# A hybrid residual block on eight cores: products of the rounded weights first, those of the lower part last

## Chip, cores and metric

One Trainium2 chip, 8 cores, one program on all of them, each core with its own 128 of the 1024 tokens. The metric is the device time in microseconds of the slowest core.

## The reference

Input `x` is 1024 tokens by 1024 channels, `mem` 256 by 1024; all is float32.

```python
u = rmsnorm(x, norm_g)
b_a, c_a, x_a, z_a, val, gate, z_b, q, z_x, g_a, g_b, g_x = split(u @ w_in)     # 12 blocks of 1024 columns
y_a = (silu(z_a) * b_a * causal_dwconv3(c_a * x_a)) @ w_out_a
y_b = (silu(z_b) * silu(layernorm(causal_dwconv31(val * sigmoid(gate)) + bias))) @ w_out_b
k, v = split(rmsnorm(mem, mem_norm_g) @ w_kv)
y_x = (silu(z_x) * softmax(q k^T / 16) v) @ w_out_x                              # 4 heads of 256
x = x + (sigmoid(g_a) * y_a + sigmoid(g_b) * y_b + sigmoid(g_x) * y_x) @ w_o
out = rmsnorm(x, final_g)
```

## The kernel before

The weights come as a stream of 72 chunks of 128 x 2048 numbers (1 MB), numbered 0 to 71 in the order `CHUNK_ORDER`. 64 of them (all but `out_a` and `out_x`) are **split** so that float32 products can be made of faster ones. ScalarE rounds a chunk to `w_hi` (L532, semaphore `hi_done`), VectorE subtracts to get the lower part `w_lo` (L770, `lo_done`), and TensorE adds three products: high by high, high by low and low by high. The activations (`u_hi`, `u_lo`, side by side in `u_parts`; `mem_hi`, `mem_lo`; `merged_hi` and so on) are split in the same way. The eight unsplit chunks are multiplied in float32 as loaded (L1081).

Every engine works through a list written out by hand, in order. The semaphores tie the lists:

- SyncE issues the loads (L462). `raw` has 4 slots, and two more later on. A slot is free when VectorE has done `w_lo` of the split chunk in it, or TensorE the unsplit one. SyncE issues in chunk order, so one slot that is late holds up all loads behind it.
- ScalarE rounds up to three chunks ahead, into 4 slots of `w_hi`; a slot is free when TensorE is done with its chunk (`chunk_done`). Between them it copies results out of PSUM and makes tap products of the 31-tap convolution (L518).
- VectorE makes `w_lo` up to two or three chunks ahead. Between them it does the normalisations, `mem_lo` (in `mem_rest`, L787), sums of PSUM halves, tap sums, and the layer norm.
- TensorE waits once for each chunk, for `lo_done`, and then takes all its products. `rows_product` (L1056) has activations as the stationary operand and 512 weight columns moving: 12 products a chunk. `pair_chunk` (L1092), for `gate`, `val`, `c_a`, `x_a`, has the weights stationary: for each of 16 blocks, one product with `w_hi` on both halves of `u_parts` (L1107, 316 or 260 columns) and one with `w_lo` on `u_hi` (L1109, 158 or 130). `key_tile` (L1113) has 48 products of 256 columns, `last_tile` (L1135) 24.

The start of the list is `gate` and `val` in turns (chunks 0 to 7), with the transposes of `mem` (`turn_mem`) around chunk 7. These wait for the scaled `mem_rows` (VectorE, L829) and for `mem_lo`; then come `g_a` (8 to 11), `k`, `v` (12 to 19), `c_a` and `x_a` (20 to 27), and so on to `out_b` (64 to 67) and `o` (68 to 71). `out_b` needs `y_b_lo`, the end of VectorE's chain through the layer norm. In the first chunk the waits are finer: each half of its weights has semaphores of its own, and `first_parts_ready` (L1166) waits for `u_lo_done` along the way.

Of the kernel before, what the change touches and what calls it, by code (L numbers as in the profile page):

```python
# [15 lines left out]
P = 128  # L16
D = 1024
S = 1024
MEM = 256
KB = D // P  # L20
# [16 lines left out]
COLS = 512  # L37
TILE_BLOCKS = COLS // P
CHUNK_KB = KB // 2
CHUNK = CHUNK_KB * COLS  # L40
QUARTER = COLS // 2
PAIR = 2
# [39 lines left out]
SPLIT_AT = {c: m for m, c in enumerate(SPLIT_CHUNKS)}  # L82
# [63 lines left out]
def build(nc, x_own, x_halo, mem, weights, params, norm_g, mem_norm_g, final_g, out):  # L146
# [3 lines left out]
    with ctx:  # L150
        place = [(nc.sbuf_base + 31) // 32 * 32]

        def sbuf(name, shape, dtype=F32, at=None):
            size = int(np.prod(shape[1:])) * 4
            offset = place[0] if at is None else at
            if at is None:
                place[0] += (size + 31) // 32 * 32
            return nc.alloc_sbuf_tensor_at(name, shape, dtype, offset=offset)
# [4 lines left out]
        def region(size):  # L163
            at = place[0]
            place[0] += size
            return at
# [6 lines left out]
        w_lo = sbuf("w_lo", [P, SPLIT_SLOTS, CHUNK], F32R)  # L173
# [10 lines left out]
        u_hi = u_parts[:, :, 0:WIN]  # L184
# [8 lines left out]
        at = region(4 * block_bytes + 128)  # L193
        xn_own = sbuf("xn_own", [P, D], at=at)
        xn_halo = sbuf("xn_halo", [P, D], at=at + block_bytes)
        mem_hi = sbuf("mem_hi", [P, KB, MEM], F32R, at=at)
        mem_lo = sbuf("mem_lo", [P, KB, MEM], F32R, at=at + 2 * block_bytes)
# [13 lines left out]
        at = region(6 * block_bytes)  # L211
# [16 lines left out]
        at = region(8 * block_bytes)  # L228
# [11 lines left out]
        merged_hi = sbuf("merged_hi", [P, KB, TOK], F32R, at=at + 4 * block_bytes)  # L240
        merged_lo = sbuf("merged_lo", [P, KB, TOK], F32R, at=at + 5 * block_bytes)
# [25 lines left out]
        main = ctx.enter_context(nc.psum_tensor("main", [P, 6, COLS], F32))  # L267
# [4 lines left out]
        bank = {("g_a", 0): 4, ("g_a", 1): 5, ("k", 0): 0, ("k", 1): 2, ("v", 0): 4, ("v", 1): 0,  # L272
                ("z_a", 0): 2, ("z_a", 1): 3, ("b_a", 0): 4, ("b_a", 1): 5, ("z_b", 0): 2, ("z_b", 1): 3,
                ("q", 0): 4, ("q", 1): 5, ("z_x", 0): 2, ("z_x", 1): 3, ("out_a", 0): 4, ("out_a", 1): 5,
                ("g_x", 0): 2, ("g_x", 1): 3, ("g_b", 0): 4, ("g_b", 1): 5, ("out_x", 0): 2, ("out_x", 1): 3,
                ("out_b", 0): 4, ("out_b", 1): 5, ("o", 0): 2, ("o", 1): 3}

        def one_bank(kind, n):
            return main[:, bank[kind, n], :]

        def last_quarter(q):

            return one_bank(*(("o", 1) if q else ("out_b", 0)))[:, 0:QUARTER]
# [4 lines left out]
        def pair_banks(kind, j):  # L288

            turn_of = 2 * j + {"gate": 0, "val": 1, "c_a": 1, "x_a": 2}[kind]  # L290
            return slice(turn_of % 3 * 2, turn_of % 3 * 2 + 2)
# [32 lines left out]
        def sem(name):  # L324
            return ctx.enter_context(nc.semaphore(name))
# [3 lines left out]
        first_half_hi = sem("first_half_hi")  # L329
        first_half_lo = sem("first_half_lo")  # L330
        hi_done = sem("hi_done")
        lo_done = sem("lo_done")
# [715 lines left out]
        def _(pe):  # L1048
            own = slice(HALO, WIN)

            def parts(c, k, cols):

                at = slice(k * COLS + cols.start, k * COLS + cols.stop)
                return w_hi[:, SPLIT_AT[c] % SPLIT_SLOTS, at], w_lo[:, SPLIT_AT[c] % SPLIT_SLOTS, at]

            def rows_product(kind, n, h, rows_hi, rows_lo, rows, into):  # L1056

                c = CHUNK_AT[kind, n, h]
                pe.wait_ge(lo_done, SPLIT_AT[c] + 1)
                for k in range(CHUNK_KB):  # L1060
                    at = h * CHUNK_KB + k
                    hi, lo = parts(c, k, slice(0, COLS))
                    pe.matmul(into, rows_hi[:, at, rows], hi, start=at == 0, stop=False)  # L1063
                    pe.matmul(into, rows_hi[:, at, rows], lo, start=False, stop=False)  # L1064
                    last = pe.matmul(into, rows_lo[:, at, rows], hi, start=False, stop=at == KB - 1)  # L1065
                return last

            def part(kind, n, h, rows_hi=u_hi, rows_lo=u_lo, rows=own):
                rows_product(kind, n, h, rows_hi, rows_lo, rows, one_bank(kind, n)).then_inc(chunk_done, 1)
# [15 lines left out]
            def value_tile(n):  # L1085
                for h in range(2):
                    for b in range(MB):
                        last = rows_product("v", n, h, mem_hi, mem_lo, slice(b * P, (b + 1) * P),
                                            main[:, bank["v", n] + b, :])
                    last.then_inc(chunk_done, 1)  # L1090

            def pair_chunk(kind, j, columns, width, before=None):  # L1092

                c = CHUNK_AT[(kind, *HALVES[j])]
                slot = SPLIT_AT[c] % SPLIT_SLOTS
                if before:
                    pe.wait_ge(first_half_lo, 1)
                else:
                    pe.wait_ge(lo_done, SPLIT_AT[c] + 1)
                for at in range(KB):  # L1100
                    if before:
                        before(at)
                    both = u_parts[:, at, :].rearrange("p (a t) -> p a t", a=2)[:, :, columns]
                    for b in range(PAIR):
                        cols = slice((at * PAIR + b) * P, (at * PAIR + b + 1) * P)
                        into = main[:, pair_banks(kind, j).start + b, 0:2 * width]
                        pe.matmul(into.rearrange("p (a t) -> p a t", a=2), w_hi[:, slot, cols], both,  # L1107
                                  start=at == 0, stop=False)
                        last = pe.matmul(into[:, 0:width], w_lo[:, slot, cols], u_hi[:, at, columns],  # L1109
                                         start=False, stop=at == KB - 1)  # L1110
                last.then_inc(chunk_done, 1)

            def key_tile(n):  # L1113

                for h in range(2):
                    c = CHUNK_AT["k", n, h]
                    pe.wait_ge(lo_done, SPLIT_AT[c] + 1)
                    for k in range(CHUNK_KB):
                        at = h * CHUNK_KB + k
                        for b in range(TILE_BLOCKS):  # L1120
                            hi, lo = parts(c, k, slice(b * P, (b + 1) * P))
                            into = main[:, bank["k", n] + b // 2, b % 2 * MEM:(b % 2 + 1) * MEM]
                            pe.matmul(into, hi, mem_hi[:, at, :], start=at == 0 and b % 2 == 0, stop=False)  # L1123
                            pe.matmul(into, hi, mem_lo[:, at, :], start=False, stop=False)  # L1124
                            last = pe.matmul(into, lo, mem_hi[:, at, :], start=False, stop=at == KB - 1 and b % 2 == 1)  # L1125
                    last.then_inc(chunk_done, 1)

            def turn_rows(rows, n):
# [6 lines left out]
            def last_tile(h):  # L1135

                c = CHUNK_AT["o", 1, h]
                pe.wait_ge(lo_done, SPLIT_AT[c] + 1)
                for q in range(2):
                    for k in range(CHUNK_KB):  # L1140
                        at = h * CHUNK_KB + k
                        hi, lo = parts(c, k, slice(q * QUARTER, (q + 1) * QUARTER))
                        pe.matmul(last_quarter(q), merged_hi[:, at, :], hi, start=at == 0, stop=False)
                        pe.matmul(last_quarter(q), merged_hi[:, at, :], lo, start=False, stop=False)
                        last = pe.matmul(last_quarter(q), merged_lo[:, at, :], hi, start=False, stop=at == KB - 1)
                    if h == 1:
                        last.then_inc(last_quarters_done, 1)
                if h == 0:
                    last.then_inc(chunk_done, 1)
# [9 lines left out]
            for f in range(KB // 2):  # L1159
                for j in range(2):  # L1160
                    cols = slice((2 * f + j) * P, (2 * f + j + 1) * P)
# [4 lines left out]
            def first_parts_ready(at):  # L1166
                if at % 2 == 0:
                    pe.wait_ge(u_lo_done, at // 2 + 1)
                if at == KB // 2:
                    pe.wait_ge(lo_done, 1)  # L1170


            def turn_mem(f):
# [84 lines left out]
            for h in range(HEADS):  # L1258
                for j in range(HEAD_KB):
                    at = h * HEAD_KB + j  # L1260
                    pe.matmul(score[:, h, :], q_hi[:, at, :], k_hi[:, at, :], start=j == 0, stop=False)
                    pe.matmul(score[:, h, :], q_hi[:, at, :], k_lo[:, at, :], start=False, stop=False)
                    last = pe.matmul(score[:, h, :], q_lo[:, at, :], k_hi[:, at, :], start=False, stop=j == HEAD_KB - 1)
# [17 lines left out]
            for h in range(HEADS):  # L1281
                cols = slice(h * HEAD_DIM, (h + 1) * HEAD_DIM)
                for b in range(MB):
                    pe.matmul(score[:, h, :], prob_hi[:, b, h, :], v_hi[:, b, cols], start=b == 0, stop=False)
                    pe.matmul(score[:, h, :], prob_hi[:, b, h, :], v_lo[:, b, cols], start=False, stop=False)
                    last = pe.matmul(score[:, h, :], prob_lo[:, b, h, :], v_hi[:, b, cols], start=False, stop=b == MB - 1)
# [97 lines left out]
```

## Time and profile before

| what | value |
|---|---|
| time, median of 3 runs | 304.28 us (304.1 to 304.43) |
| profiled execution, span of its slowest core (core 3) | 302.8 us |
| own time of that execution | not listed apart; the median of the runs stands 1.48 us above its span |
| spans of the 8 cores | 292.9 to 302.8 us |
| TensorE, VectorE, ScalarE busy | 282.7, 244.8, 226.5 us |
| moved by DMA | 79.70 MB, mean 263 GB/s |
| granted TensorE clock, mean on core 3 | 0.963 |

The table gives the share of work, not the bound. The rows further down give the bound by stage. A clock of 1.00 is 2.4 GHz, one of 0.50 is 1.2 GHz. PE is TensorE, PEld its weight loads, DVE VectorE, ACT ScalarE, SP SyncE. Ends of matmuls are modelled, so the distance between starts is what a product costs in a row of them.

### The profile page before, as it was taken

What the parts mean: (1) busy time and instruction counts of PE and PEld (TensorE: products, weight loads), DVE (VectorE), ACT (ScalarE), POOL (GpSimd) and SP (SyncE); (2) the same over time, 40 slices, a digit from 0 to 9 for tenths busy, and PEclk for the clock granted to TensorE, in tenths of its full rate; (3) what the DMA queues carried; (4) which work ended last, traced back from release to release, by engine and by line L of the source; (5) the groups of instructions that cost most, each with busy time, mean ns of one, the idle gap of its engine ahead of it and who ended that gap; (6) DMA issues with size and microseconds to landing.
All of it is one profiled execution on the core that took longest, in us unless ns stands there. A gap on an engine that the chain in (4) does not pass through costs nothing.

```text
span 302.8 us, 4062 instructions; the slowest of 8 cores (292.9 to 302.8 us)
## 1 busy us (share of the span) xinstructions
PE 282.7 (93%) x1544; PEld 236.8 (78%) x1544; DVE 244.8 (81%) x259; ACT 226.5 (75%) x358; POOL 0.7 (0%) x6
## 2 busy tenths in 40 slices
PE   8699994999999999999999999999999999949992
PEld 8499993989999889999887678676756876427892
DVE  1675657886999996798999899799989992596974
ACT  3466738379999975788998899898789641895553
POOL 0000000000000000000000000000000000000000
PEclk9969999699999999999999999999999999987998
DMA  5999995898656568578889999999959999999101
GB/s 161 300 313 347 261 327 201 281 245 303 199 225 209 209 221 272 202 277 244 290 253 294 334 337 331 353 332 352 333 223 304 308 301 333 355 271 296 61 0 69
DMA packets 11872, 79.70 MB, mean 263 GB/s; under 512 B 1327, under 2 KB 1455, under 8 KB 2765
## 3 DMA queue, kind: packets, MB, share of 16 engines
q1 hardware_dynamic: 11853, 79.45, 79.5%
q8 instruction: 12, 0.20, 0.3%
q14 instruction: 7, 0.06, 0.1%
HBM read 78.92 MB, written 0.52 MB: 262 GB/s over the span
## 4 chain that ended last, share of the span: by engine, by line
PE 50%; DVE 20%; DMA 16%; ACT 7%; issue 6%; SPq 0%; DVEq 0%; ACTq 0%
PE main L1107 15%; DMA raw<-weights 13%; DVE w_lo L770 11%; PE main L1063 6%; PE main L1065 6%; PE main L1064 6%; PE main L1109 6%; ACT w_hi L532 4%; PE main L1125 3%; PE main L1124 3%; PE main L1123 3%; DMA norm_gain<-norm_g 2%; DVE conv_b L743 2%; ACT tap_products L518 1%; DVE conv_b L759 1%
## 5 line engine op out<-in xcount | busy, mean ns | idle before, releaser
L770 DVE TENSOR_TENSOR w_lo<-raw,w_hi 128x2048 fp32r<-128x2048 f32 x58 | 132.4, 2285 | 19.6 <-ACT w_hi L532 19.6
L532 ACT ACTIVATE w_hi<-raw 128x2048 fp32r<-128x2048 f32 x58 | 110.6, 1911 | 29.1 <-DMA raw<-weights 22.9
L1107 PE MATMUL main<-u_parts,w_hi 128*128 128x316 f32 (+1 forms) x256 | 68.3, 359 | 1.6 <-DVE w_lo L770 1.6
L1109 PE MATMUL main<-u_parts,w_lo 128*128 128x158 f32 (+1 forms) x256 | 60.7, 237 | 0.0
L518 ACT ACTIVATE tap_products<-glu,param 128x128 f32<-128x128 f32 x176 | 55.5, 390 | 1.7 <-DVE conv_b L743 1.7
L1063 PE MATMUL main<-w_hi,u_parts 128*128 128x512 f32 x128 | 52.8, 412 | 2.2 <-DVE w_lo L770 2.2
L1107 PEld LDWEIGHTS main<-u_parts,w_hi 128*128 128x128 f32 x256 | 51.4, 201 | 2.1 <-issue 1.8
L1109 PEld LDWEIGHTS main<-u_parts,w_lo 128*128 128x128 f32 x256 | 52.1, 204 | 0.0
L1065 PE MATMUL main<-w_hi,u_parts 128*128 128x512 f32 x128 | 50.6, 395 | 0.0
L1064 PE MATMUL main<-w_lo,u_parts 128*128 128x512 f32 x128 | 50.4, 393 | 0.0
L1063 PEld LDWEIGHTS main<-w_hi,u_parts 128*128 128x128 f32 x128 | 24.1, 188 | 10.3 <-DVE w_lo L770 2.8
L1065 PEld LDWEIGHTS main<-w_hi,u_parts 128*128 128x128 f32 x128 | 24.0, 188 | 5.8
L1064 PEld LDWEIGHTS main<-w_lo,u_parts 128*128 128x128 f32 x128 | 24.1, 188 | 5.6 <-issue 0.7
L743 DVE TENSOR_TENSOR conv_b<-conv_b,tap_products 128x1024 f32<-128x1024 f32 x22 | 26.8, 1218 | 0.0
L759 DVE SCALAR_TENSOR_TENSOR conv_b<-glu,param,conv_b 128x128 f32<-128x128 f32 x64 | 18.1, 346 | 1.1
L1125 PE MATMUL main<-mem_hi,w_lo 128*128 128x256 f32 x64 | 18.0, 281 | 0.0
L1124 PE MATMUL main<-mem_lo,w_hi 128*128 128x256 f32 x64 | 18.0, 281 | 0.0
L1123 PE MATMUL main<-mem_hi,w_hi 128*128 128x256 f32 x64 | 18.0, 281 | 0.0
L1065 PE MATMUL main<-w_hi,mem_lo 128*128 128x512 f32 x32 | 12.8, 399 | 0.0
L1064 PE MATMUL main<-w_lo,mem_hi 128*128 128x512 f32 x32 | 12.6, 394 | 0.0
L1063 PE MATMUL main<-w_hi,mem_hi 128*128 128x512 f32 x32 | 12.6, 392 | 0.0
L1123 PEld LDWEIGHTS main<-mem_hi,w_hi 128*128 128x128 f32 x64 | 12.1, 189 | 0.0
(184 smaller groups left out, 368.3 us busy)
## 6 DMA issues: line engine op xcount, KB each, us to landing
raw<-weights SPq DMA_DIRECT2D x64, 1024.0 KB, 7.8
raw_after_a<-weights SPq DMA_DIRECT2D x5, 1024.0 KB, 9.9
raw_after_taps<-weights SPq DMA_DIRECT2D x2, 1024.0 KB, 9.2
raw<-weights SPq DMA_DIRECT2D x2, 512.0 KB, 9.6
mem_rows<-mem SPq DMA_DIRECT2D x2, 512.0 KB, 12.6
x_res<-x_own SPq DMA_DIRECT2D x1, 512.0 KB, 5.0
norm_gain<-norm_g SPq DMA_DIRECT2D x1, 512.0 KB, 7.4
mem_gain<-mem_norm_g SPq DMA_DIRECT2D x1, 512.0 KB, 15.9
```

The lines of the kernel that those rows point to most:

```text
L518: act.activation(tap_products[:, tap % 2, c, :], window, ACT.Copy, scale=weight).then_inc(tap_multiplied, 1)
L532: act.activation(w_hi[:, m % SPLIT_SLOTS, :], raw_chunk(n), ACT.Copy).then_inc(hi_done, 1)
L743: dve.tensor_tensor(conv_b[:], conv_b[:], tap_products[:, tap % 2, :, :], ALU.add).then_inc(tap_added, 1)
L770: dve.tensor_tensor(w_lo[:, m % SPLIT_SLOTS, :], raw_chunk(n), w_hi[:, m % SPLIT_SLOTS, :].bitcast(F32), ALU.subtract).then_inc(lo_done, 1)
L1063: pe.matmul(into, rows_hi[:, at, rows], hi, start=at == 0, stop=False)
L1064: pe.matmul(into, rows_hi[:, at, rows], lo, start=False, stop=False)
L1065: last = pe.matmul(into, rows_lo[:, at, rows], hi, start=False, stop=at == KB - 1)
L1107: pe.matmul(into.rearrange("p (a t) -> p a t", a=2), w_hi[:, slot, cols], both, start=at == 0, stop=False)
L1109: last = pe.matmul(into[:, 0:width], w_lo[:, slot, cols], u_hi[:, at, columns], start=False, stop=at == KB - 1)
L1123: pe.matmul(into, hi, mem_hi[:, at, :], start=at == 0 and b % 2 == 0, stop=False)
L1124: pe.matmul(into, hi, mem_lo[:, at, :], start=False, stop=False)
L1125: last = pe.matmul(into, lo, mem_hi[:, at, :], start=False, stop=at == KB - 1 and b % 2 == 1)
```

## The change

TensorE's list alone is changed. In each chunk the products that need `w_hi` stand first, behind a wait for `hi_done`, and those that need `w_lo` last, behind a wait for `lo_done`. A value chunk does this for each of its two groups of rows, and a last-tile chunk for each of its two quarters. No product is added or taken away.

```diff
             def rows_product(kind, n, h, rows_hi, rows_lo, rows, into):
                 c = CHUNK_AT[kind, n, h]
+                pe.wait_ge(hi_done, SPLIT_AT[c] + 1)
+                for k in range(CHUNK_KB):
+                    at = h * CHUNK_KB + k
+                    hi, _ = parts(c, k, slice(0, COLS))
+                    pe.matmul(into, rows_hi[:, at, rows], hi, start=at == 0, stop=False)
+                    pe.matmul(into, rows_lo[:, at, rows], hi, start=False, stop=False)
                 pe.wait_ge(lo_done, SPLIT_AT[c] + 1)
                 for k in range(CHUNK_KB):
                     at = h * CHUNK_KB + k
-                    hi, lo = parts(c, k, slice(0, COLS))
-                    pe.matmul(into, rows_hi[:, at, rows], hi, start=at == 0, stop=False)
-                    pe.matmul(into, rows_hi[:, at, rows], lo, start=False, stop=False)
-                    last = pe.matmul(into, rows_lo[:, at, rows], hi, start=False, stop=at == KB - 1)
+                    _, lo = parts(c, k, slice(0, COLS))
+                    last = pe.matmul(into, rows_hi[:, at, rows], lo, start=False, stop=at == KB - 1)
...
             def pair_chunk(kind, j, columns, width, before=None):
                 if before:
-                    pe.wait_ge(first_half_lo, 1)
+                    pe.wait_ge(first_half_hi, 1)
                 else:
-                    pe.wait_ge(lo_done, SPLIT_AT[c] + 1)
+                    pe.wait_ge(hi_done, SPLIT_AT[c] + 1)
...
-                        last = pe.matmul(into[:, 0:width], w_lo[:, slot, cols], u_hi[:, at, columns],
-                                         start=False, stop=at == KB - 1)
+                pe.wait_ge(lo_done, SPLIT_AT[c] + 1)
+                for at in range(KB):
+                    for b in range(PAIR):
+                        cols = slice((at * PAIR + b) * P, (at * PAIR + b + 1) * P)
+                        into = main[:, pair_banks(kind, j).start + b, 0:width]
+                        last = pe.matmul(into, w_lo[:, slot, cols], u_hi[:, at, columns], start=False, stop=at == KB - 1)
...
             def first_parts_ready(at):
                 if at % 2 == 0:
                     pe.wait_ge(u_lo_done, at // 2 + 1)
                 if at == KB // 2:
-                    pe.wait_ge(lo_done, 1)
+                    pe.wait_ge(hi_done, 1)
```

`key_tile` and `last_tile` are changed in the same manner. The lists of the other engines are the same.

The first place is TensorE's list around chunk 7 (`val`, last pair) and the transposes of `mem` ahead of it and behind it. Before, it ends chunk 6 and goes on so:

```order
L1109 MATMUL main<-u_parts,w_lo 128x158
L1179 MATMUL turn<-ident,mem_rows 128x128 [waits mem_scaled]
L1179 MATMUL turn<-ident,mem_rows 128x128 x3
L1107 MATMUL main<-u_parts,w_hi 128x316 [waits lo_done,gate_summed]
L1109 MATMUL main<-u_parts,w_lo 128x158
```

After, from the same point to the transposes behind it:

```order
L1196 MATMUL turn<-ident,mem_rows 128x128 [waits mem_scaled]
L1196 MATMUL turn<-ident,mem_rows 128x128 x3
L1111 MATMUL main<-u_parts,w_hi 128x316 [waits hi_done,gate_summed]
L1111 MATMUL main<-u_parts,w_hi 128x316 x15
L1118 MATMUL main<-u_parts,w_lo 128x158 [waits lo_done]
L1118 MATMUL main<-u_parts,w_lo 128x158 x15
L1196 MATMUL turn<-ident,mem_rows 128x128 [waits mem_scaled,val_summed]
L1196 MATMUL turn<-ident,mem_rows 128x128 x3
L1196 MATMUL turn<-ident,mem_rows 128x128 [waits mem_lo_done,mem_scaled]
```

The 16 wide products now wait for the rounding alone, the 16 narrow ones stand together behind the wait for the lower part.

The second place is TensorE's list across the border of two 512-column chunks, 8 and 9 (`g_a`). Before:

```order
L1063 MATMUL main<-w_hi,u_parts 128x512
L1064 MATMUL main<-w_lo,u_parts 128x512
L1065 MATMUL main<-w_hi,u_parts 128x512
L1063 MATMUL main<-w_hi,u_parts 128x512 [waits lo_done]
L1064 MATMUL main<-w_lo,u_parts 128x512
```

After:

```order
L1063 MATMUL main<-w_hi,u_parts 128x512
L1064 MATMUL main<-w_hi,u_parts 128x512
L1069 MATMUL main<-w_lo,u_parts 128x512 [waits lo_done]
L1069 MATMUL main<-w_lo,u_parts 128x512 x3
L1063 MATMUL main<-w_hi,u_parts 128x512 [waits hi_done]
L1064 MATMUL main<-w_hi,u_parts 128x512
```

The border's wait is now one for `hi_done`, and a second one stands 8 products into the chunk, ahead of the last 4.

## Rows read from the trace of the kernel before

**Rows 1.** the page's first line: span, instructions and all cores.

```profile
span 302.8 us, 4062 instructions; the slowest of 8 cores (292.9 to 302.8 us)
```

**Rows 2.** core 3, busy time of each engine by stretch; first line: columns.

```profile
core 3: us, PE busy (x) PEld busy (x) DVE busy (x) ACT busy (x) POOL busy (x), PEclk, DMA share, GB/s
60.00:147.00 87.00, 87.00 (x601) 80.44 (x599) 77.41 (x89) 74.66 (x134) 0.00 (x0) 1.00 0.71 238
156.00:208.00 52.00, 49.81 (x218) 38.86 (x217) 47.61 (x37) 47.83 (x74) 0.00 (x0) 1.00 0.99 330
208.00:227.00 19.00, 19.00 (x77) 12.14 (x76) 17.84 (x29) 16.27 (x39) 0.00 (x0) 1.00 0.81 288
51.50:58.40 6.90, 5.99 (x25) 6.02 (x26) 6.87 (x7) 3.38 (x4) 0.00 (x0) 0.51 0.60 195
271.20:276.70 5.50, 5.49 (x13) 4.33 (x14) 5.46 (x4) 2.84 (x2) 0.00 (x0) 0.50 1.03 277
```

**Rows 3.** waits of TensorE: us in total, times, longest.

```profile
PE main L1063 <- DVE y_b_lo L787: 4.2, 1, 4.2
...
PE main L1063 <- DVE w_lo L770: 2.2, 5, 0.7
PE main L1107 <- DVE w_lo L770: 1.6, 1, 1.6
```

**Rows 4.** the chain that ended last: start us, us, what.

```profile
246.29 12.28 DMA raw<-weights
...
271.21 0.79 PE main L1063
```

**Rows 5.** timeline of TensorE: start us, us, what, idle before.

```profile
50.11 0.66 PE L1179 MATMUL turn<-ident,mem_rows 128*128 128x128 f32 x4 [2.63 <-DVE mem_rows L829]
52.41 0.60 PE L1107 MATMUL main<-u_parts,w_hi 128*128 128x316 f32 x1 [1.64 <-DVE w_lo L770]
...
59.30 1.04 PE L1179 MATMUL turn<-ident,mem_rows 128*128 128x128 f32 x8
60.10 0.48 PE L1063 MATMUL main<-w_hi,u_parts 128*128 128x512 f32 x1
```

**Rows 6.** timeline of ScalarE and VectorE, same columns.

```profile
44.66 1.92 ACT L532 ACTIVATE w_hi<-raw 128x2048 fp32r<-128x2048 f32 x1 [4.58 <-DMA raw<-weights]
...
55.70 0.68 DVE L787 TENSOR_TENSOR mem_lo<-turn,mem_hi 128x512 fp32r<-128x512 f32 x1
```

**Rows 7.** core 0, busy time by stretch; columns as in rows 2.

```profile
50.90:54.30 3.40, 3.40 (x16) 3.40 (x16) 3.40 (x4) 2.33 (x3) 0.00 (x0) 0.50 0.77 289
```

**Rows 8.** core 0, timeline of TensorE; columns as in rows 5.

```profile
48.15 0.66 PE L1179 MATMUL turn<-ident,mem_rows 128*128 128x128 f32 x4 [1.08 <-DVE mem_rows L829]
50.44 0.38 PE L1107 MATMUL main<-u_parts,w_hi 128*128 128x316 f32 x1 [1.63 <-DVE w_lo L770]
```

**Rows 9.** timeline of VectorE and TensorE around the scores.

```profile
212.60 0.68 DVE L787 TENSOR_TENSOR q_lo<-turn,q_hi 128x512 fp32r<-128x512 f32 x1
...
214.29 0.28 PE L1261 MATMUL main<-k_hi,q_hi 128*128 128x256 f32 x1
```

**Rows 10.** timeline of SyncE's queue: a load issued behind `out_a`.

```profile
220.80 0.33 SPq L462 DMA_DIRECT2D raw_after_a<-weights  x1
```

**Rows 11.** core 3, busy time by stretch of one width; columns as in rows 2.

```profile
22.40:47.20 24.80, 24.80 (x193) 24.56 (x192) 13.37 (x12) 15.61 (x19) 0.00 (x0) 1.00 0.98 314
72.00:94.40 22.40, 22.40 (x191) 22.40 (x190) 20.50 (x27) 22.40 (x48) 0.00 (x0) 1.00 0.68 237
94.60:116.80 22.20, 22.20 (x98) 17.87 (x97) 21.89 (x24) 16.99 (x29) 0.00 (x0) 1.00 0.59 203
117.00:146.80 29.80, 29.80 (x257) 29.80 (x256) 24.07 (x29) 24.84 (x39) 0.00 (x0) 1.00 0.74 247
```

**Rows 12.** timeline of TensorE across a chunk's border.

```profile
62.74 0.39 PE L1065 MATMUL main<-w_hi,u_parts 128*128 128x512 f32 x1
62.97 0.40 PE L1063 MATMUL main<-w_hi,u_parts 128*128 128x512 f32 x1
```

More of the change, by code:

```diff
@@ L1116, in key_tile @@
                     c = CHUNK_AT["k", n, h]
+                    blocks_of = [(k, b) for k in range(CHUNK_KB) for b in range(TILE_BLOCKS)]
+                    pe.wait_ge(hi_done, SPLIT_AT[c] + 1)
+                    for k, b in blocks_of:
+                        at = h * CHUNK_KB + k
+                        hi, _ = parts(c, k, slice(b * P, (b + 1) * P))
+                        into = main[:, bank["k", n] + b // 2, b % 2 * MEM:(b % 2 + 1) * MEM]
+                        pe.matmul(into, hi, mem_hi[:, at, :], start=at == 0 and b % 2 == 0, stop=False)
+                        pe.matmul(into, hi, mem_lo[:, at, :], start=False, stop=False)
                     pe.wait_ge(lo_done, SPLIT_AT[c] + 1)
-                    for k in range(CHUNK_KB):
+                    for k, b in blocks_of:
                         at = h * CHUNK_KB + k
[L1120 to L1125, printed above, removed]
+                        _, lo = parts(c, k, slice(b * P, (b + 1) * P))
+                        into = main[:, bank["k", n] + b // 2, b % 2 * MEM:(b % 2 + 1) * MEM]
+                        last = pe.matmul(into, lo, mem_hi[:, at, :], start=False, stop=at == KB - 1 and b % 2 == 1)
                     last.then_inc(chunk_done, 1)
@@ L1137, in last_tile @@
                 c = CHUNK_AT["o", 1, h]
-                pe.wait_ge(lo_done, SPLIT_AT[c] + 1)
                 for q in range(2):
+                    pe.wait_ge(hi_done, SPLIT_AT[c] + 1)
                     for k in range(CHUNK_KB):
                         at = h * CHUNK_KB + k
-                        hi, lo = parts(c, k, slice(q * QUARTER, (q + 1) * QUARTER))
+                        hi, _ = parts(c, k, slice(q * QUARTER, (q + 1) * QUARTER))
                         pe.matmul(last_quarter(q), merged_hi[:, at, :], hi, start=at == 0, stop=False)
-                        pe.matmul(last_quarter(q), merged_hi[:, at, :], lo, start=False, stop=False)
-                        last = pe.matmul(last_quarter(q), merged_lo[:, at, :], hi, start=False, stop=at == KB - 1)
+                        pe.matmul(last_quarter(q), merged_lo[:, at, :], hi, start=False, stop=False)
+                    pe.wait_ge(lo_done, SPLIT_AT[c] + 1)
+                    for k in range(CHUNK_KB):
+                        at = h * CHUNK_KB + k
+                        _, lo = parts(c, k, slice(q * QUARTER, (q + 1) * QUARTER))
+                        last = pe.matmul(last_quarter(q), merged_hi[:, at, :], lo, start=False, stop=at == KB - 1)
                     if h == 1:
```

## The prediction

> **What bounds the kernel now.** First the cores: the slowest, core 3, needs 302.8 us, the quickest 292.9 [rows 1], and the time is that of the slowest. So I cost the change on core 3 and use another core as evidence only. The median of the timed runs, 304.28, stands 1.48 us above the profiled span (what lies around the span, and the difference between runs); I carry that unchanged. Then the engines by stage [rows 2]: from 60 to 147 us TensorE is busy 87.00 of 87.00 us, VectorE 77, ScalarE 75, at a DMA share of 0.71, so TensorE sets the pace. From 156 to 208 the DMA share is 0.99 at 330 GB/s and TensorE lacks 2.2 us: the weight stream sets it. Then TensorE's waits [rows 3]: for `w_lo` 1.6 us once (L1107) and 2.2 us in five waits (L1063), for `y_b_lo` 4.2. The change acts on the first two. Last, the chain that ended last [rows 4]: a load issued at 246.29 lands 12.28 us later, at 258.57, and from there the chain goes through ScalarE and VectorE to TensorE's start of `out_b` at 271.21. Late in the kernel it counts when that load lands.
>
> **The one early wait.** Ahead of chunk 7 (`val`, last pair) TensorE waits 2.63 us for `mem_rows`, does four transposes (50.11 to 50.77), waits 1.64 us more for `w_lo`, and starts at 52.41 [rows 5]. The rounded half was ready at 44.66 + 1.92 = 46.58 [rows 6]. In 51.5 to 58.4 the granted clock is 0.51, in effect the 1.2 GHz level [rows 2], after two waits with 0.66 us of work between them. So this chunk takes 6.9 us, to 59.30; at 2.4 GHz its 32 products take 4.1 (24.80 us for 192 or 193 products, 0.129 each [rows 11]).
>
> After the change the 16 `w_hi` products start at 50.77. Being the wide ones they take over half of the 4.1 us, so they end after 52.8, and `w_lo` is there at 52.4: the new wait inside the chunk costs nothing here. Open is how long the clock stays low. The wait for `mem_rows` remains, so I expect the fall at 51.5 to remain, but with no idle time behind it. Core 0 shows such a case: it waits 1.1 and 1.6 us at the same two places [rows 8], works on from 50.9, and is at 0.50 for 3.4 us with TensorE busy all the while [rows 7], where core 3, idle 0.9 us longer into its stretch, stays low for some 6.9. So on core 3: 0.73 us at full rate (50.77 to 51.5), 3.4 at half (worth 1.7), 4.1 - 0.73 - 1.7 = 1.67 at full, end at 56.57 instead of 59.30. The eight transposes behind take 0.80 (59.30 to 60.10 [rows 5]); the second four need `mem_lo`, which VectorE ends at 56.38 [rows 6], just in time. `g_a` then starts at 57.4, not 60.10: **2.7 us**. Bounds: at half rate until 58.4 the chunk ends at 50.77 + 0.73 + 2 x 3.37 = 58.24, a gain of 1.1. At full rate it ends at 54.9, and `mem_lo` at 56.38, 0.1 to start and four transposes of 0.1 hold `g_a` to 56.9: a gain of 3.2. I take 2.7, by core 0. The Trainium skill (TensorE: Matmul & The Clock Gate, "Why this matters for your kernels") advises keeping TensorE continuously busy against drops of its clock; read as saying that without this wait the rest is harmless, it makes this term 3.2.
>
> Is it kept? From 60 to 147 us TensorE has no idle time [rows 2], and it frees the slots in which ScalarE rounds, and so through VectorE those that SyncE waits for. Both have idle time in that stage (10 and 12 us of 87), so they can follow, and the saturated stream begins and ends 2.7 us earlier.
>
> **The later waits.** The 2.2 us before L1063 lie where the stream sets the pace. The `w_hi` part of a 512-column chunk is 8 products of 0.23, 1.8 us, so TensorE may run up to that far ahead of now, without a load coming sooner for it. The lead ends at the scores: they need `q_lo`, which VectorE ends at 213.28, and start at 214.29 now [rows 9]; with 0.2 to start, 0.8 us of lead passes. Behind them TensorE alone frees the slots of the unsplit chunks (`out_a`), and SyncE issues a load the moment it is through, as at 220.80 [rows 10]; in that stage the DMA share is 0.81 [rows 2], so earlier issues do land earlier. Of the 0.8 I give the landing at 258.57 **0.6 us**; bounds 0 (VectorE's own chain issues that load at 246.29 [rows 4]) and 0.8. After 271 no wait for `w_lo` is on the chain: 0.
>
> **Edits with no gain.** The first chunk waits for `first_half_hi` and `hi_done`, but beside each stands a wait for `u_lo_done`, which VectorE reaches only after the same halves of `w_lo`: 0. Chunks 0 to 6 end ahead of the 2.63 us wait for `mem_rows`, which VectorE and ScalarE set after a load that landed at 44.6 [rows 5, 6]: 0, with that much cover for a loss too.
>
> **What it could add.** (a) Waits: TensorE has 69 for weights now and 141 after, 72 more. One already met costs nothing at a chunk's border: the starts 62.74 and 62.97 across the border of chunks 8 and 9 are 0.23 apart [rows 12], as all in the 512-column stage [rows 11]. Bounds 0 and 0.01 each, 0.7 us in all; I take 0. (b) The order of widths. Wide and narrow products now alternate, 0.257 us a pair at 316/158 columns, 0.232 at 260/130; 256 columns take 0.117, 512 take 0.23 [rows 11], 128-column transposes 0.10 [rows 5]. No row has two wide ones in a row. From below, 0.117 + 0.10 = 0.217 a pair; from above, the line from 256 to 512 gives 0.145 for 316 and 0.12 for 260, with 0.117 for a narrow one 0.262 and 0.237. Uncovered are chunk 7 (16 pairs) and eight 260/130 chunks (128): -2.6 to +0.7 us. Costs that simply add, 0.145 + 0.112, give today's 0.257 and don't depend on the order: 0. (c) TensorE comes earlier to the wait for `y_b_lo`, which grows from 4.2 us; the wait is hidden, but behind it the clock is at 0.50 for 5.5 us [rows 2]. A stretch longer or shorter by the 3.4 us of [rows 7] is 1.7 us more or less. I take 0.
>
> Sum: 302.8 - 2.7 - 0.6 = 299.5 us of span, **301.0 us** as measured. Its own range is 299.3 to 303.0, from the bounds of the first term and of (c).
>
> **Rivals.** (1) *The stream absorbs it.* If the loads of 156 to 208 us, at share 0.99, land when they land now, the early 2.7 us turn into idle time of TensorE, and the 0.6 is left: 303.7. Against: up to 147 the slots, not the DMAs (0.71), hold the loads back, so the full stretch should only begin sooner. The Trainium skill (DMA: Bandwidth & Descriptors, "Bandwidth") gives each core of a pair that both stream about 358 GB/s; beside the 330 here, that leaves little to catch up with. Chance 0.14. (2) *The later low clock goes too.* 5.5 us at half rate are worth 2.75: 298.2. For: it comes and goes with the wait before it. Against: by (c) that wait grows. Chance 0.08. (3) *Slower by waits inside a chunk.* If a weight load can't be fetched ahead across a wait, each costs a load of 0.18 us (PEld takes 17.87 us for 97 [rows 11]). Where TensorE is the bound (chunks 0 to 27, the last 8) 42 of them cost 7.7, less 3.3: 308.7. It decides from 0.08 us a wait on. Against: [rows 12]. Chance 0.06. (4) *Slower by the clock.* As (1), and the longer wait before `y_b_lo` brings 3.4 us more of half rate: 303.7 + 1.7 = 305.4. Chance 0.06. (5) *It doesn't do what it says*: `w_lo` ends last wherever TensorE waits, and the wait only moves inside the chunk: 304.3. Against: 46.58 and 52.4 in chunk 7. Chance 0.04.
>
> **How the numbers follow.** The forecast has 0.62. About 0.2%, 0.6 us, can be told from no change. Faster: 0.62, (2), and half of (1), 0.77. Same: the other half and (5), 0.11. Slower: (3) and (4), 0.12. The range runs from 298.0, for (2), to 304.0, for (1), and leaves out (3), (4) and (5), 0.16.
>
> **What would show it.** Right: no idle time for `w_lo` before chunk 7, whose products start where the transposes end; a clock of 0.50 for 3.4 us there on the slowest core; `g_a` 2.7 us earlier, and the same shift at 147 us and where the load for `out_b` lands; a chunk of 32 products still taking 4.1 us; no gap at the wait inside a 512-column chunk. Wrong: a shift that is there at 147 and gone by 208 (1); gaps at the new waits (3); a low clock of over 5.5 us behind `y_b_lo` (4); or another core that is slowest, for a reason of its own.

## The result, and the profile after

The changed kernel takes 301.91 us (median of 20 executions), the kernel before 304.49 us (20 executions on the same chip): ratio 0.993, 95% interval 0.9907 to 0.9954. That is 2.1 us less by the ratio and 2.6 by the medians, where 3.3 less and a time of 301.0 were forecast. A second comparison (e9 below) gives 0.9902.

The experiments fall into two groups. Beside e1 to e4 and e5 to e8 the kernel before takes 317.7 and 317.9 us, and TensorE's clock is granted at 0.81 over long stretches. Beside e9 and e10 it takes 302.3 us, beside e11 and e12 301.3, at 1.00 like the runs above. Every kernel is compared with before as run beside it on the same chip, by the ratio with its interval or, where there is none, by the medians. In the first group cores 0 to 3 have a lower clock and a longer time than cores 4 to 7 in most executions, and in all of e5 to e8, so that a ratio there rests on 2 to 6 executions of each kernel and a median compares such executions with each other; what cores 4 to 7 show by themselves is therefore given too.

The first line of the page after, against [rows 1]: core 7 is now the slowest, and the quickest and the slowest core are 1.4 and 3.9 us lower.

```profile
span 298.9 us, 4062 instructions; the slowest of 8 cores (291.5 to 298.9 us)
```

Waits of TensorE on core 7 (us in total, times, longest), against [rows 3]:

```profile
PE main L1063 <- DVE y_b_lo L787: 2.8, 1, 2.8
PE turn L1196 <- DVE mem_rows L829: 2.4, 1, 2.4
PE main L1111 <- DVE gate L845: 1.7, 1, 1.7
PE main L1278 <- DVE q_lo L787: 1.4, 1, 1.4
...
PE main L1069 <- DVE w_lo L770: 0.8, 2, 0.6
```

The 1.6 us ahead of chunk 7 are gone, and of the 2.2 us in the 512-column chunks 0.8 are left. Two waits stand here that core 3 did not have before: `q_lo`, ahead of the scores, which all eight cores now have (0.7 to 1.65 us), and `gate` ahead of chunk 5, which only core 7 has and which is covered by the wait for `mem_rows` behind it.

TensorE around chunk 7, on core 7 (start us, us, what, idle before), against [rows 5]:

```profile
50.81 1.12 PE L1196 MATMUL turn<-ident,mem_rows 128*128 128x128 f32 x4 [2.45 <-DVE mem_rows L829]
51.58 4.56 PE L1111 MATMUL main<-u_parts,w_hi 128*128 128x316 f32 x16
55.94 2.23 PE L1118 MATMUL main<-u_parts,w_lo 128*128 128x158 f32 x16
58.01 1.05 PE L1196 MATMUL turn<-ident,mem_rows 128*128 128x128 f32 x8
58.81 0.48 PE L1063 MATMUL main<-w_hi,u_parts 128*128 128x512 f32 x1
```

The chunk follows the transposes at once and has no gap before its 16 `w_lo` products. From the first transpose to `g_a` it is 8.00 us, where it was 9.99 [rows 5]: 2.0 us saved. `mem_rows` came 0.7 us later here than on core 3 before, so `g_a` starts at 58.81 against 60.10. Core 5 shows another case:

```profile
49.44 0.66 PE L1196 MATMUL turn<-ident,mem_rows 128*128 128x128 f32 x4 [1.01 <-DVE mem_rows L829]
49.85 2.56 PE L1111 MATMUL main<-u_parts,w_hi 128*128 128x316 f32 x16
52.26 1.91 PE L1118 MATMUL main<-u_parts,w_lo 128*128 128x158 f32 x16
54.00 0.61 PE L1196 MATMUL turn<-ident,mem_rows 128*128 128x128 f32 x4
55.84 0.63 PE L1196 MATMUL turn<-ident,mem_rows 128*128 128x128 f32 x4 [1.24 <-DVE mem_lo L787]
```

Here the clock is full, the chunk takes 54.00 - 49.85 = 4.15 us, and the last four transposes then wait 1.24 us for `mem_lo`: the wait ahead of the chunk is gone, and a new one stands behind it.

Stretches of core 7 (columns as in [rows 2]), against those rows:

```profile
49.80:56.60 6.80, 5.79 (x24) 5.79 (x25) 6.77 (x7) 5.52 (x7) 0.00 (x0) 0.50 0.57 212
60.00:147.00 87.00, 87.00 (x600) 80.31 (x600) 78.14 (x91) 74.96 (x135) 0.00 (x0) 1.00 0.76 243
156.00:208.00 52.00, 51.16 (x218) 38.65 (x217) 46.21 (x37) 46.62 (x75) 0.00 (x0) 1.00 0.99 327
208.00:227.00 19.00, 17.58 (x77) 11.79 (x76) 17.87 (x31) 16.27 (x39) 0.00 (x0) 1.00 0.86 309
268.20:271.60 3.40, 3.15 (x7) 2.48 (x8) 3.37 (x4) 3.08 (x2) 0.00 (x0) 0.50 1.03 296
```

The clock column is the first to read: half rate still lasts 6.8 us at chunk 7, and it begins at 49.8 us, inside the wait for `mem_rows`. At `out_b` it lasts 3.4 us, where core 3 before had 6.8 (270.0 to 276.8, of which 5.5 behind the start of `out_b`). TensorE's idle time in 156 to 208 has shrunk from 2.2 to 0.8 us, while 208 to 227, which had none, now has 1.4. The end of the chain (start us, us, what), against [rows 4], and the start of `out_b`:

```profile
245.93 9.88 DMA raw<-weights
255.84 1.92 ACT w_hi L532
...
268.45 0.79 PE main L1063
```

The load lands at 255.81 instead of 258.57, and `out_b` starts at 268.45 instead of 271.21: 2.8 us earlier. The load was issued only 0.4 us earlier, though; it took 9.88 us instead of 12.28, and these two traces, of two different cores, don't show why.

### The profile page after: what moved, and what is told of

It is laid out like the page before. It is cut to its first block, busy times and chain, and to the rows that moved or that the text cites. A ratio compares the mean times of both kernels' runs of the same rounds, so it can differ in the third digit from the quotient of the medians.

```text
span 298.9 us, 4062 instructions; the slowest of 8 cores (291.5 to 298.9 us)
## 1 busy us (share of the span) xinstructions
PE 279.8 (94%) x1544; PEld 233.5 (78%) x1544; DVE 244.5 (82%) x259; ACT 226.9 (76%) x358; POOL 0.7 (0%) x6
## 4 chain that ended last, share of the span: by engine, by line
PE 38%; DMA 25%; DVE 20%; issue 7%; ACT 7%; SPq 1%; DVEq 0%; ACTq 0%
DMA raw<-weights 25%; DVE w_lo L770 10%; PE main L1111 6%; PE main L1063 6%; PE main L1064 6%; PE main L1069 6%; PE main L1118 4%; ACT w_hi L532 4%; PE main L1131 3%; PE main L1132 3%; PE main L1138 3%; DVE conv_b L743 2%; ACT tap_products L518 1%; DVE conv_b L759 1%; DVE mem_rows L829 1%
## 5 line engine op out<-in xcount | busy, mean ns | idle before, releaser
L1111 PE MATMUL main<-u_parts,w_hi 128*128 128x316 f32 (+1 forms) x256 | 40.7, 315 | 1.7 <-DVE gate L845 1.7
L1111 PEld LDWEIGHTS main<-u_parts,w_hi 128*128 128x128 f32 x256 | 37.9, 204 | 1.9 <-DVE gate L845 1.9
L1069 PE MATMUL main<-w_lo,u_parts 128*128 128x512 f32 x128 | 35.6, 400 | 0.8 <-DVE w_lo L770 0.8
L1118 PE MATMUL main<-u_parts,w_lo 128*128 128x158 f32 (+1 forms) x256 | 30.8, 274 | 0.0
L1118 PEld LDWEIGHTS main<-u_parts,w_lo 128*128 128x128 f32 x256 | 30.6, 194 | 0.0
L1069 PEld LDWEIGHTS main<-w_lo,u_parts 128*128 128x128 f32 x128 | 23.4, 188 | 8.3 <-DVE w_lo L770 3.5
L1131 PE MATMUL main<-mem_hi,w_hi 128*128 128x256 f32 x64 | 15.2, 280 | 0.0
L1132 PE MATMUL main<-mem_lo,w_hi 128*128 128x256 f32 x64 | 15.2, 280 | 0.0
L1132 PEld LDWEIGHTS main<-mem_lo,w_hi 128*128 128x128 f32 x64 | 12.0, 188 | 0.0
L1085 PE MATMUL main<-raw,conv_a 128*128 128x512 f32 x24 | 10.8, 592 | 0.0
```

What stands on the lines that cost most here:

```text
L1069: last = pe.matmul(into, rows_hi[:, at, rows], lo, start=False, stop=at == KB - 1)
L1118: last = pe.matmul(into, w_lo[:, slot, cols], u_hi[:, at, columns], start=False, stop=at == KB - 1)
```

## The experiments

### e1 and e2: chunk 7 alone, and all but chunk 7

Both forms of `pair_chunk` stand in the kernel, and one line picks: the first below in e1, the second in e2. e1 takes everything else from the kernel before, e2 from the change.

```diff
+ chosen = pair_chunk_new if (kind, j) == ("val", PAIRS - 1) else pair_chunk_old
+ chosen = pair_chunk_new if (kind, j) != ("val", PAIRS - 1) else pair_chunk_old
```

> The kernel before, with the new order and the two waits in one chunk alone: chunk 7 (val, last pair). My theory: the early wait carries nearly the whole gain, and it is kept to the end, so this is faster than before by 1.5 to 2.7 us (ratio 0.991 to 0.995), with g_a starting as early as in the changed kernel. Rival 1 (the stream absorbs an early shift, the gain is from the waits behind 150 us): within 0.5 us of before. Rival 2 (the change's gain is half early, half late): about 1 us faster.

> The changed kernel, with chunk 7 (val, last pair) in the old order behind its one wait. My theory: g_a starts as before the change, and what is left is the later lead of TensorE, at most 0.8 us and more likely lost, since every core now waits 0.7 to 1.65 us for q_lo ahead of the scores: 0 to 0.6 us faster than before. The rival (the gain comes from the waits behind 150 us): 1.5 to 2.5 us faster. If the 71 added waits or the order of widths cost anything, it shows here as slower than before.

Measured: e1 0.9918 (0.9882 to 0.9953), e2 1.001 (0.9929 to 1.0091). On cores 4 to 7 alone e1 ends 1.2 us earlier on average, e2 0.2 later. One chunk of 72 brings a gain by itself; the other 63 changed ones bring none that can be told, though e2's interval is wide (2.3 us less to 2.9 more). Both ran at 0.81, where TensorE has no idle time from 156 to 208 us, so e2 says little of the later waits at 1.00; e11 below does. e1 was not repeated at 1.00.

### e3: the new order behind the old waits

```diff
- pe.wait_ge(hi_done, SPLIT_AT[c] + 1)
+ pe.wait_ge(lo_done, SPLIT_AT[c] + 1)
```

in every chunk, and likewise in the first.

> The changed kernel's order of products, but each chunk begins only when its lower part is there (the wait on the rounded weights is put on the lower part instead; the waits inside a chunk stay, already met). My theory: order and met waits cost nothing, so this is the kernel before within 0.5 us, with starts 0.257 us apart a pair at 316 and 158 columns. Rival (wide products in a row are cheaper or dearer): up to 2.6 us faster, or 0.7 slower. Rival (a wait inside a chunk costs a weight load, 0.18 us each): 7 us slower.

Measured: 1.0019 (0.9978 to 1.006), or 0.7 us less to 1.9 more. On core 1, chunk 6 of e3, in the new order, and the transposes behind it:

```profile
43.51 2.52 PE L1111 MATMUL main<-u_parts,w_hi 128*128 128x316 f32 x16
45.86 1.91 PE L1118 MATMUL main<-u_parts,w_lo 128*128 128x158 f32 x16
47.61 0.61 PE L1196 MATMUL turn<-ident,mem_rows 128*128 128x128 f32 x4
```

The chunk takes 47.61 - 43.51 = 4.10 us, as with alternating widths [rows 11]. Neither the order nor a wait already met costs or gains anything that can be told; rival 3, with its 7.7 us, is out.

### e4: the transposes of the memory rows behind chunk 7

```diff
-                if j == PAIRS - 1:
-                    turn_mem(0)
...
                 pair_chunk("val", j, all_tokens, WIN)
+            turn_mem(0)
```

`mem_round(0)` and `mem_rest(0)` move behind the loop too, on ScalarE and VectorE.

> The changed kernel, with the four transposes of the memory rows (and the rounding and the lower part that follow them on ScalarE and VectorE) moved from ahead of chunk 7 to behind it, so that the wait for mem_rows no longer holds chunk 7. My theory: chunk 7 starts where chunk 6 ends, near 48.4 us, takes its rounded half to 50.6, and then waits inside for the lower part, which VectorE ends near 53; g_a starts 1.5 to 3 us earlier than in the changed kernel and that shift is kept to the end: 1 to 3 us faster than the changed kernel. Rival (the stream or the core with the latest loads now sets the end): no faster than the changed kernel. Rival (the low parts of the memory rows come late and the keys wait): a wait for mem_lo ahead of the k chunks, same or slower.

Measured: 318.82 us against 317.70, slower by the medians, and cores 4 to 7 end 3.2 us later on average. TensorE on core 1 of e4:

```profile
46.90 2.51 PE L1108 MATMUL main<-u_parts,w_hi 128*128 128x316 f32 x16
50.92 2.02 PE L1115 MATMUL main<-u_parts,w_lo 128*128 128x158 f32 x16 [1.50 <-DVE w_lo L768]
52.77 1.05 PE L1193 MATMUL turn<-ident,mem_rows 128*128 128x128 f32 x8
58.25 1.09 PE L1193 MATMUL turn<-ident,mem_rows 128*128 128x128 f32 x4 [4.43 <-DVE mem_lo L785]
58.99 0.78 PE L1060 MATMUL main<-w_hi,u_parts 128*128 128x512 f32 x1
```

Chunk 7 did start as expected, but the third group of transposes needs a buffer of `turn` back, and the rounding and the lower part that free it now come behind chunk 7 as well: 4.43 us for `mem_lo`. I had put that wait ahead of the keys; it is ahead of `g_a`. The step that I moved was a link of a chain of three engines, and its head start was what covered the chain.

### e5: ScalarE takes a gate product before it rounds chunk 7

Why is `mem_rows` late? Core 7 of the changed kernel, on VectorE:

```profile
47.68 0.49 DVE L845 TENSOR_TENSOR gate<-main,gate_low 128x316 f32<-128x316 f32 x1 [3.61 <-ACT gate_low L593]
48.09 0.15 DVE L825 RECIPROCAL stat<-stat 128x2 f32<-128x2 f32 x1
48.28 2.48 DVE L829 SCALAR_TENSOR_TENSOR mem_rows<-mem_rows,stat,mem_gain 128x1024 f32<-128x1024 f32 x2
```

and on ScalarE:

```profile
45.36 1.92 ACT L532 ACTIVATE w_hi<-raw 128x2048 fp32r<-128x2048 f32 x1 [4.24 <-DMA raw<-weights]
47.18 0.41 ACT L593 ACTIVATE gate_low<-main 128x316 f32<-128x316 f32 x1
```

The gate product of chunk 4, which TensorE ended near 38.2, waits on ScalarE behind the rounding of chunk 7, and so for that chunk's load; VectorE is idle for 3.61 us, and `mem_rows` stands behind it.

```diff
-                pair_ready("gate", j)
+                pair_ready("gate", j, 2 if j == PAIRS - 2 else 3)
```

> The changed kernel; ScalarE takes the low part of the gate product of pair 2 (chunk 4) before it rounds chunk 7 rather than behind it. In the changed kernel ScalarE waits 4.24 us for chunk 7's load with that gate product already done, VectorE waits 3.61 us for ScalarE, and mem_rows, for which TensorE waits 2.4 us ahead of chunk 7, comes behind both. My theory (this chain sets mem_rows, and a shift at chunk 7 is kept to the end): mem_rows 2 to 3.5 us earlier, TensorE's wait for it gone or under 0.5 us, g_a 1.5 to 4 us earlier than in the changed kernel (more where the low clock goes too), and 1.5 to 4 us faster than it. Rival (mem_norm waits for its own loads, or chunk 7's weights are next): TensorE's wait ahead of chunk 7 stays, or turns into one for w_hi of chunk 7, and the gain is under 0.7 us. Rival (the stream absorbs): g_a earlier, the end not.

Measured: 313.45 us against 317.90, 1.4% less, where e1 gave 0.8% in the same group; cores 4 to 7 end 2.6 us earlier on average. The change by itself was not run beside e5. On core 3, the slowest:

```profile
48.92 0.61 PE L1196 MATMUL turn<-ident,mem_rows 128*128 128x128 f32 x4
49.28 2.56 PE L1111 MATMUL main<-u_parts,w_hi 128*128 128x316 f32 x16
51.68 1.91 PE L1118 MATMUL main<-u_parts,w_lo 128*128 128x158 f32 x16
53.43 1.04 PE L1196 MATMUL turn<-ident,mem_rows 128*128 128x128 f32 x8
54.23 0.47 PE L1063 MATMUL main<-w_hi,u_parts 128*128 128x512 f32 x1
```

No wait is left in these five rows. The latest `g_a` of the eight cores starts at 54.2 us, against 57.0 in e1.

### e6 and e8: products of no use in two waits

```diff
+ for _ in range(12):
+     pe.matmul(turn[:, 0, 0:2 * WIN], u_parts[:, 0, 0:P], u_parts[:, 0, :], start=True, stop=True)
```

This is e6, ahead of `turn_mem(0)`; e8 has 16 of them, into the bank of `out_b`, ahead of the wait for `y_b_lo` and behind the one for `g_b_done`, which it takes first.

> The changed kernel with 12 products of no use (316 columns, 0.145 us each, 1.7 us together) in TensorE's wait for mem_rows ahead of chunk 7. In the changed kernel 4 of 8 cores show a granted clock of 0.50 for 3.4 or 6.8 us there. My theory (the idle time ahead brings the low clock, and it is the low clock that kept 1.3 us of my 2.7 from the slowest core): no core or few are at 0.50 between 45 and 65 us, cores whose wait is over 1.7 us get g_a 1.7 to 3.4 us earlier, cores without that wait get it up to 1.7 us later, and the whole is faster than the changed kernel by 0 to 1.5 us. Rival (the low clock comes of something else than the wait): as many cores low, and 0.5 to 1.5 us slower.

> The changed kernel with 16 products of no use (316 columns, 0.145 us each, 2.3 us together) in TensorE's wait for y_b_lo ahead of out_b, which is 2.6 to 4.2 us on the eight cores. In the changed kernel six cores show a granted clock of 0.50 for 3.4 to 5.3 us behind that wait. My theory (the wait brings the low clock, and it lies on the path that sets the end): out_b starts as before, fewer cores at 0.50 behind it, 0.5 to 1.7 us faster than the changed kernel. Rival (the low clock is not of the wait, or TensorE is not the bound behind it): within 0.5 us of the changed kernel.

Measured for e6: 315.15 us against 317.90, 0.9% less, about what e1 gave without the filling; cores 4 to 7 end 0.4 us earlier on average, not told from none. No core shows 0.50 between 45 and 65 us. But none of e1 does either, and one core of e8, both with the new chunk 7 and no filling there, so e6 leaves open whether the filling keeps the clock up. No gain of its own can be seen: cores that hardly waited started later, and on others `mem_lo` is the bound behind the chunk, as on core 1:

```profile
46.57 1.92 PE L1209 MATMUL turn<-u_parts 128*128 128x316 f32 x12
49.35 0.66 PE L1196 MATMUL turn<-ident,mem_rows 128*128 128x128 f32 x4 [0.86 <-DVE mem_rows L829]
...
55.76 0.63 PE L1196 MATMUL turn<-ident,mem_rows 128*128 128x128 f32 x4 [1.24 <-DVE mem_lo L787]
```

Measured for e8: 317.28 us against 317.90, 0.2% less, so most of the change's gain is lost; cores 4 to 7 end 1.3 us later than before. Core 1:

```profile
281.05 3.25 PE L1334 MATMUL main<-u_parts 128*128 128x316 f32 x16
284.13 0.43 PE L1063 MATMUL main<-w_hi,y_b_hi 128*128 128x512 f32 x1
```

The filling takes 3.1 us and `out_b` starts right behind it, without a wait. In this group the wait for `y_b_lo` is short (0 to 1.1 us on the cores of e5), so the filling was in the way. The expectation had the waits and the low clock of the changed kernel at 1.00 in mind, and counted six cores with it at `out_b`, where there are four, with 3.4 us each. e8 says nothing about the low clock, and at 1.00 it wasn't tried.

### e7 and e11: the late chunks alone

The new order and waits in `rows_product` from `z_a` on and in `last_tile`, all else as before; e7 ran at 0.81, e11 at 1.00.

```diff
+ late = CHUNK_AT[kind, n, h] >= CHUNK_AT["z_a", 0, 0]
+ return (rows_product_new if late else rows_product_old)(kind, n, h, *of)
```

> The kernel before, with the new order and the two waits in the chunks from z_a on (28 to 71) alone. My theory: TensorE runs ahead of the lower parts between 170 and 205 us by up to 1.8 us a chunk, and loses that again in a wait for q_lo ahead of the scores; 0 to 0.6 us faster than before. Rival (the later lead carries a part of the gain that the runs on the slower-clocked chip could not show): 0.7 to 2 us faster.

> The kernel before, with the new order and the two waits in the chunks from z_a on (28 to 71) alone, once more: the first such run fell on a chip at 0.81 over long stretches, where TensorE and not the stream sets the pace between 170 and 205 us, and gave 1.6 us less than before by the medians. My theory: 0 to 0.6 us faster than before where the clock is at 1.00, with TensorE up to 1.8 us ahead of the lower parts between 170 and 205 us and a wait for q_lo of 0.7 us or more ahead of the scores. Rival (the later lead is a part of the gain of its own): 0.7 to 2 us faster.

Measured: e7 316.32 us against 317.90 by medians, with no interval; e11 0.9984 (0.9951 to 1.0018). e7 looks like a gain, but from `g_a` to the end its cores need 253.6 us (median of eight), those of e2, with the same late chunks, 254.5, and those of e1, with the old ones, 254.1: no order in that, and on cores 4 to 7 e7 gains nothing (0.0 us). I count e7 as open and go by e11: 0.5 us, not told from none. The lead is there all the same: from `g_a` to `g_x` the cores of e11 need 148.9 us (median), those of before 151.1. The cores then wait 0.4 to 1.4 us for `q_lo`.

### e9, e10 and e12: the change once more, and `q_lo` early

```diff
-                tile_ready("z_x", n)
+                tile_ready("z_x", n, 1 if n else 3)
...
-                split_to(end_of("z_x", n) + 2)
+                split_to(end_of("z_x", n) + (1 if n else 2))
```

This puts ScalarE's `q_hi` ahead of the rounding of chunk 49 and ten taps, and VectorE's `q_lo` ahead of chunk 49's lower part. e12 is the change with this, e10 has e5's edit as well, e9 is the change itself.

> The changed kernel itself, beside which the orders of this call are read. Every theory: 0.4 to 1.0% faster than before. My theory adds that on a chip at 0.81 over long stretches the ratio is the same, since the gain is made ahead of 60 us.

> The changed kernel with two orders moved on ScalarE and VectorE: the low part of the gate product of pair 2 ahead of the rounding of chunk 7 (as alone before), and the second halves of y_x, q_hi and q_lo ahead of the rounding and the lower part of chunk 49 (g_x) and the ten taps between. My theory (q_lo ahead of the scores is where the later lead of TensorE is lost): TensorE's wait for q_lo is gone (0.7 to 1.65 us in the changed kernel), the scores start that much nearer to the end of g_x, and the whole is faster than the changed kernel by 1.5 to 4 us from the first edit and by 0 to 1 from the second. Rival (behind the scores the stream or VectorE is the bound): no wait for q_lo, and only the first edit's gain, 2 us.

> The changed kernel with the second halves of y_x, q_hi and q_lo taken ahead of chunk 49's rounding and lower part, and nothing else moved. My theory (a lead of 0.7 to 1.65 us is lost at the wait for q_lo): that wait is gone, out_a's second chunk starts 0.7 to 1.5 us sooner behind g_x's first, and the whole is 0 to 1 us faster than the changed kernel, ratio to before 0.986 to 0.992. Rival (what follows is bound by VectorE or by the loads): the wait is gone and out_b starts as in the changed kernel, ratio 0.990 to 0.993.

Measured: e9 0.9902 (0.9868 to 0.9936), e12 0.9883 (0.9839 to 0.9926), e10 0.9781 (0.9728 to 0.9835), 295.0 us beside 299.33 for e9. The scores' first product on core 7 of the change:

```profile
210.45 1.10 PE L1069 MATMUL main<-w_lo,u_parts 128*128 128x512 f32 x4
212.97 0.39 PE L1278 MATMUL main<-k_hi,q_hi 128*128 128x256 f32 x1 [1.42 <-DVE q_lo L787]
```

and on core 7 of e12:

```profile
205.90 1.10 PE L1069 MATMUL main<-w_lo,u_parts 128*128 128x512 f32 x4
206.84 0.28 PE L1278 MATMUL main<-k_hi,q_hi 128*128 128x256 f32 x1
```

The wait is gone on all cores. From `g_a` to `out_b` the cores of e12 need 206.8 us (median) against 208.7 in e9, and to the end 237.3 against 238.7: the lead now arrives. The times of e12 and e9 overlap; that the edit alone saves time is shown by the traces only. e10 beats both kernels: 2.2% under before, and 1.4% under the change by the medians on the same chip. e5's edit was not run alone at 1.00; that it gives about half of the gain is inferred from e12, which lacks it and has 0.9883.

## Why the prediction was right, and where it wasn't

**Direction, place and persistence held.** e1 puts the gain at chunk 7. It is kept: from `g_a` to the end a core needs 239.5 us before and 239.2 after (medians of eight), and over the eight cores before, `g_a` from 53.6 to 60.1 us goes with ends from 292.9 to 302.8. The stream didn't absorb the shift (rival 1). The slowest cores of the two profiled runs lie 3.9 us apart, more than the times do: 1.3 us at `g_a`, 1.6 at `z_a` (145.21 against 146.83), 2.8 at `out_b`, and another 1.1 behind it, where half rate lasts 3.4 us less. What comes behind `g_a` in that pair is mostly a difference between two cores and not between the kernels, by the medians.

**The first term was mis-sized, at the step "3.4 at half".** On the slowest core the stretch of 0.50 stayed 6.8 us, and it came at 49.8 us, ahead of the transposes, so the "0.73 us at full rate" was gone too: from the first transpose to `g_a` 2.0 us were saved instead of 2.7. Over five kernels with the old chunk 7's wait (before, e2, e3, e7, e11) and five with the new (the change, e1, e8, e9, e12), 40 cores each, the time from the first transpose to `g_a` falls into classes:

| low clock at chunk 7 | old chunk 7 | new chunk 7 |
|---|---|---|
| 6.8 us | 9.3 to 10.3 us | 8.0 us |
| 3.4 us | 8.8 us | 6.9 us |
| none | 5.3 to 7.2 us | 5.3 to 6.8 us |
| cores with a low clock | 23 of 40 | 9 of 40 |
| mean | 8.0 us | 6.5 us |

Within a class with low clock some 1.9 us go (the 8.0 us is one core alone); without it hardly anything, since the wait for `mem_lo`, which I called just in time, becomes the bound at 6.8 us (the prediction's upper bound was that very point, 56.9 - 50.1). And "I expect the fall to remain" was wrong for most cores: with the second wait gone the low clock is rarer, not only shorter. In the profiled run after, the four cores that waited 2.4 to 2.8 us for `mem_rows` show it, the four that waited 1.2 or less don't; the border isn't sharp, as core 7 of e12 shows it after 1.4 us and core 4 of e1 doesn't after 2.1. The latest `g_a` of an execution moves from 58.9 to 57.3 us on average over those kernels, 1.6 us.

**The second term, 0.6 us, could not be told from none** (e11: 0.5 us, between 1.5 less and 0.5 more; e2: none). The lead grew as forecast, to some 2 us at `g_x`, and most of it was lost at the wait for `q_lo`, where I let 0.8 pass; what passed (`g_a` to `out_b`, 209.9 us before, 209.4 after, 208.7 in e9 and e11) was in part taken back behind `out_b` (29.8, 29.7, 30.4 and 30.6 us to the end). e12 shows what it is worth once that wait is gone.

**The terms of zero held**: 72 met waits and the order of widths (e3), and the first chunk, whose change is in e2 as well, without a gain. The low clock behind `y_b_lo` stays open in size. From `out_b` to the third chunk of `o` a core needs 17.8 us without a low clock, 19.3 with 3.4 us of it. In the profiled runs it is on 4 of 8 cores before, 4 after, 5 in e9, 6 in e12 and 7 in e10 and e11: as feared in (c), an earlier TensorE seems to meet it more often, and gives 1.5 us back where it does. Single executions don't settle that.

Against the 3.3 us forecast stand 2.1 and, in e9, 3.0: the size was near, the composition wasn't. The latest `g_a` accounts for 1.6 of it. The rest, 0.5 to 1.4 us, no run separates from none; the prediction's 0.6 for the later waits may be in it.

## What to carry to other kernels

Before splitting every wait, find the one that the end depends on: here one chunk of 72 held all of the gain that could be told. When a wait is removed, look for the operation that was "just in time" behind it (`mem_lo`, `q_lo`); it is the next bound, and the cure here was to let a short operation on an in-order engine go ahead of one that waits for a load, as in e5 and e10. A step that moves takes its successors on other engines along (e4).

## What the hardware showed

- The granted clock fell to 0.50, the 1.2 GHz level, on cores with two shorter waits as well as on cores with one long one: on core 0 of before after waits of 1.1 and 1.6 us with 0.66 us of work between [rows 8]. The Trainium skill (TensorE: Matmul & The Clock Gate, "HAM oscillation — how this bites in real kernels") warns of idle gaps of TensorE; the trace agrees in that each fall at chunk 7 came with such waits, and shows that a pair of shorter ones can do. It doesn't always: core 5 of before had waits of 0.04 and 1.63 us and stayed at 1.00.
- The same program was granted 1.00 from 156 to 208 us in one run (e11) and 0.81 to 0.83 in another (e7). The DMA share is 0.96 or more in both, but TensorE is idle for 0.6 to 2.6 us of the 52 at 1.00 and has no idle time at 0.81, so a wait that matters in one run is covered in the other. The record gives both runs the same chip number, so that the level goes with the chip is not shown. Core 3 of e5 at 0.81:

```profile
156.00:208.00 52.00, 52.00 (x205) 43.35 (x205) 47.77 (x34) 47.71 (x76) 0.00 (x0) 0.81 1.00 332
```

- A low clock of 3.4 us at chunk 7 costs 0.1 us (6.91 against 6.79 us) where `mem_lo` is the bound behind it, and 1.5 us at `out_b`, where TensorE is.
